# First head's keys and gathered values: the order of their loads among the stores of q

## The chip, the cores and the metric

The kernel runs on the 8 cores of one Trainium2 chip. Each core runs the same program on its own part of the tokens, and no core sends data to another. The time is device microseconds of one execution, that of the slowest core.

## What is computed

One layer of a hybrid encoder. The input is normalised and goes through one projection, whose columns are the attention's q, k, v and gate, and a Fourier branch with its gate. q and k are normalised per head and rotated in their first quarter; each head attends over three dilated windows, which are merged by their softmax denominators. The gated branches are joined, projected and added to the input. Cut to the part that matters:

```python
proj = jnp.einsum('bsd,de->bse', h, w_in)
q, k, v, g_a, u_f, g_f = jnp.split(proj, [A, 2 * A, 3 * A, 4 * A, 4 * A + F], axis=-1)
q = _partial_rope(_rmsnorm(q.reshape(B, S, N_HEADS, HEAD_DIM), q_norm_gain))
k = _partial_rope(_rmsnorm(k.reshape(B, S, N_HEADS, HEAD_DIM), k_norm_gain))
...
attn = _dilated_attention(q, k, v).reshape(B, S, A)   # windows (128, 1), (512, 4), (2048, 16)
attn = attn * jax.nn.silu(g_a.astype(jnp.float32))
four = _fourier_mix(u_f, w_fourier) * jax.nn.silu(g_f.astype(jnp.float32))
mix = jnp.concatenate([attn, four], axis=-1).astype(x.dtype)
return x + jnp.einsum('bse,ed->bsd', mix, w_out)
```

## The kernel before

Every core owns 2048 tokens and also reads 1024 neighbouring tokens for keys and values. The program is written out by hand per engine (TensorE, ScalarE, VectorE, GpSimd = POOL, SyncE = SP), and semaphores alone order the engines.

**Projection.** The projection is a list of 225 items (`ITEMS`), each one PSUM bank of 128x512 results from 16 matmuls (line 850 where tokens are the moving operand). There are four banks (`NA`), so TensorE may run four items ahead of their eviction. The last 32 items are q: unit by unit, head by head, four blocks of tokens each; `FIRST_Q` is the number of the first of them, 193, called F below. A q item is evicted in steps. ScalarE squares it (L1122), TensorE sums the squares by a matmul with ones (L922), ScalarE makes the factor (L1158, L1161), VectorE multiplies the bank by it into one of five buffers `ot` (L1334) and prepares half of the rotation (L1345, L1346), POOL does the other half and adds them in place (L743, L746). SP then stores the buffer to DRAM (`QS`, L549). The buffer of item n is that of item n + 5, so VectorE waits before L1334 until the store of five items earlier has landed.

**SP's program.** `sp_proj` is one loop over the items; in step n it stores item n - 2 where that is a q or k item. SP takes its steps in order, and every load and store of this stage goes through its one queue. In step `FIRST_Q + 2`, after the store of item F, it waits until all earlier stores have landed and then issues what the first head and the first pair of heads need from DRAM: kT (1 MB of keys, L591), 17 tiles of values in plain order (`sp_load_v1`, L611, 1088 KB), five loads of values gathered with stride 4 (`sp_load_v4`, L616, 256 KB each) and two with stride 16 (`sp_load_v16`, L624, 1 MB each). In step `FIRST_Q + 9` it loads qT (L598).

**Attention.** It starts when the last q item is stored. Per head there are 24 score blocks (L939, L943) and 24 value blocks (L978, L980), three behind the scores. The first head's blocks 0 to 7 read the plain values, block 8 on the gathered ones with stride 4, block 10 on those with stride 16. SP loads the next head's keys and the next pair's values during the attention, by the same functions.

Of the kernel before, what the change touches and what calls it, by code (L numbers as in the profile page):

```python
# [125 lines left out]
FIRST_Q = min(it.n for it in ITEMS if it.kind == "q")  # L126
# [54 lines left out]
def stored_before(n):  # L181
    out = [0] * NO
    for it in ITEMS[:n]:
        out[it.ot] = it.ot_before + it.stores
    return out
# [92 lines left out]
def build(debug=False):  # L278
# [32 lines left out]
    with ExitStack() as st:  # L311
        sem = lambda name: st.enter_context(nc.semaphore(name))

        def SB(stack, name, shape, dt):
            return stack.enter_context(nc.sbuf_tensor("sb_" + name, shape, dt))
# [55 lines left out]
        with ExitStack() as sM:  # L371
            mixA = SB(sM, "mixA", [128, 8, NT], BF16)
            TB0 = SB(sM, "TB0", [128, 16, 512], BF16)
            with ExitStack() as s2:
                VA1 = SB(s2, "VA1", [128, 32, 256], BF16)
                VA = [SB(s2, "VA0", [128, 32, 256], BF16), VA1]
# [10 lines left out]
                VB = [VB0, SB(s2, "VB1", [128, 37, 256], BF16)]  # L387
# [40 lines left out]
        d_v4 = [sem("d_v4%d" % i) for i in range(2)]  # L428
        d_v16 = [sem("d_v16%d" % i) for i in range(2)]
# [74 lines left out]
        def v_rows(pair, first, n):  # L504
            c0 = 256 * (pair % 2)
            return VR[pair // 2, first:first + n, c0:c0 + 256]
# [3 lines left out]
        def sp_load_x(h, block, quarter):  # L510
            n = 4 * block + quarter
            if 6 <= n < 16:
                h.wait_ge(s_h, n - 6 + 1)
            elif 16 <= n < 20:
                h.wait_ge(s_h, n - 4 + 1)
            elif 20 <= n < 24:
                h.wait_ge(s_wu, 2 if n < 22 else 3)
            elif n >= 24:
                h.wait_ge(s_h, n - NXQ + 1)
            h.dma_start(out=xq[x_slot(n)][:], in_=x_t[block, quarter].rearrange("p (c t) -> p c t", c=4)  # L520
                        ).then_inc(d_xq[x_slot(n)], 16)

        def sp_load_wu(h, r):

            if r == 0:
                h.wait_ge(s_h, 12)
            elif r < 3:
                h.wait_ge(s_h, 16 + 2 * r)
            else:
                h.wait_ge(s_wu, 1)  # L530
            for ab, slot in enumerate(WU_STAGE[r]):
                h.dma_start(out=xq[slot][:], in_=w_u[r, ab].rearrange("p (c t) -> p c t", c=4)
                            ).then_inc(d_xq[slot], 16)

        def sp_store_item(h, it):
            if it.qk:
                h.wait_ge(s_rot, it.q + 1)
            else:
                h.wait_ge(s_evA, it.freed[1])
            src = ot[it.ot][:]  # L540
            if it.kind == "x":
                h.dma_start(out=US[32, 0:1, :], in_=ot[it.ot][0:1, :]).then_inc(d_ot[it.ot], 16)
                return
            if it.kind == "r":
                h.dma_start(out=US[it.us], in_=src).then_inc(d_ot[it.ot], 16)
                return
            tsl = slice(512 * it.b, 512 * it.b + 512)
            if it.kind == "q":
                h.dma_start(out=QS[it.head, :, tsl], in_=src).then_inc(d_ot[it.ot], 16)  # L549
            elif it.kind == "ga":  # L550
                h.dma_start(out=GAS[it.head, :, tsl], in_=src).then_inc(d_ot[it.ot], 16)
            elif it.kind == "gf":
                h.dma_start(out=GFS[it.head, :, tsl], in_=src).then_inc(d_ot[it.ot], 16)
            elif it.kind == "v":
                at = 512 * it.b + 128 * it.tile + (1024 if it.own else 0)
                h.dma_start(out=VR[it.half, at:at + 128, :], in_=src).then_inc(d_ot[it.ot], 16)
                if not it.own:
                    h.dma_start(out=VR[it.half, at + 3072:at + 3200, :], in_=src).then_inc(d_ot[it.ot], 16)
            else:
                if it.own:  # L560
                    at = 1024 + 512 * it.b
                    h.dma_start(out=KS[it.head, :, at:at + 512], in_=src).then_inc(d_ot[it.ot], 16)
                else:
                    h.dma_start(out=KS[it.head, :, tsl], in_=src).then_inc(d_ot[it.ot], 16)
                    at = 3072 + 512 * it.b
                    h.dma_start(out=KS[it.head, :, at:at + 512], in_=src).then_inc(d_ot[it.ot], 16)

        def sp_proj(h):
            for n in range(N_IT + 2):
                for block, quarter in X_LOADS.get(n, []):  # L570
                    sp_load_x(h, block, quarter)
                if n in WU_LOADS:
                    sp_load_wu(h, WU_LOADS[n])
                if n == FIRST_QK - 2:

                    h.wait_ge(s_h, 4 * N_XB)
                    h.dma_start(out=cosT[:], in_=rope_d[0]).then_inc(d_rope, 16)
                    h.dma_start(out=sinT[:], in_=rope_d[1]).then_inc(d_rope, 16)
                if n == FIRST_QK + 16:
                    h.dma_start(out=mk[:], in_=masks_d).then_inc(d_mk, 16)  # L580
                    h.dma_start(out=csm[:], in_=csm_d).then_inc(d_csm, 16)
                if n < N_IT and not ITEMS[n].qk:
                    sp_store_item(h, ITEMS[n])
                if n >= 2 and ITEMS[n - 2].qk:
                    sp_store_item(h, ITEMS[n - 2])
                if n == FIRST_Q + 2:

                    h.wait_ge(s_acc, FIRST_Q)
                    for o, stores in enumerate(stored_before(FIRST_Q)):
                        h.wait_ge(d_ot[o], 16 * stores)  # L590
                    h.dma_start(out=kT[0][:], in_=KS[0]).then_inc(d_hk[0], 16)  # L591
                    sp_load_v1(h, 0)
                    sp_load_v4(h, 0)
                    sp_load_v16(h, 0)
                if n == FIRST_Q + 9:
                    for o, stores in enumerate(stored_before(FIRST_Q + 4)):
                        h.wait_ge(d_ot[o], 16 * stores)
                    h.dma_start(out=qT[0][:], in_=QS[0]).then_inc(d_hq[0], 16)  # L598
# [9 lines left out]
        def sp_load_v1(h, pair):  # L608
            if pair >= 2:
                h.wait_ge(s_pv, 2 * N_BLOCKS * (pair - 1))  # L610
            h.dma_start(out=VB[pair % 2][:, 0:17, :], in_=v_rows(pair, 960, 2176).rearrange("(i p) c -> p i c", p=128)  # L611
                        ).then_inc(d_v1[pair % 2], 16)

        def sp_load_v4(h, pair):
            for i in range(5):
                h.dma_start(out=VB[pair % 2][:, 17 + i:37:5, :],  # L616
                            in_=v_rows(pair, 768 + 512 * i, 512).rearrange("(p r) c -> p r c", r=4)
                            ).then_inc(d_v4[pair % 2], 16)

        def sp_load_v16(h, pair):  # L620
            if pair >= 2:
                h.wait_ge(s_pv, 2 * N_BLOCKS * (pair - 1))
            for i in range(2):
                h.dma_start(out=VA[pair % 2][:, i:32:2, :],  # L624
                            in_=v_rows(pair, 2048 * i, 2048).rearrange("(p r) c -> p r c", r=16)
                            ).then_inc(d_v16[pair % 2], 16)

        def sp_program(h):
            for quarter in range(4):
# [9 lines left out]
            sp_load_x(h, 1, 0)  # L639
            sp_load_x(h, 1, 1)  # L640
            sp_proj(h)

            h.wait_ge(s_acc, N_IT)
# [950 lines left out]
```

## Time and profile before

| | us |
|---|---|
| median of 3 runs (lowest to highest) | 1455.33 (1452.94 to 1455.75) |
| the profiled execution | 1455.71 |
| its span on the slowest core, core 5 | 1454.0 |
| spans of cores 2 and 7 | 1453.3, 1452.7 |
| spans of the five other cores | 1438.9 to 1448.9 |
| TensorE busy (matmuls), share of the span | 1300.8 (89%) |
| VectorE, ScalarE, POOL busy | 851.6, 514.2, 394.9 |

All rows are from that one execution; times in a timeline run from the span's start. "Idle" in brackets is the time in which the engine did nothing before this instruction, and behind it stands what ended that time. Issue times of SP (SPq) are the time that SP's instruction took, landing is the time from issue until the data had arrived.

### The profile page before, as it was taken

The numbers are of one execution on the slowest core, as the hardware profiler recorded it, in microseconds if no ns is written. First come the engines' busy times: TensorE is split into PE (matmuls) and PEld (weight loads), VectorE is DVE, ScalarE is ACT, GpSimd is POOL, SyncE is SP. The second block draws the span as 40 slices with busy tenths as digits, with TensorE's granted clock in tenths as the row PEclk, the third lists the DMA queues.
The fourth block names the chain that finished last, engine by engine and source line by source line (L and its number), as shares of the span: only waits on it lengthen the run. The fifth ranks groups of instructions, "written<-read, shape, count | busy, mean of one in ns | idle before, by whom it ended". The sixth has DMA issues, their size and how long they took to land.

```text
span 1454.0 us, 22301 instructions; the slowest of 8 cores (1438.9 to 1454.0 us)
## 1 busy us (share of the span) xinstructions
PE 1300.8 (89%) x6838; PEld 630.9 (43%) x6838; DVE 851.6 (59%) x1056; ACT 514.2 (35%) x903; POOL 394.9 (27%) x286
## 2 busy tenths in 40 slices
PE   1789996998969693999999989979999988999998
PEld 0334442443434341444444434446666643444444
DVE  5367789676997952478885038876766625212121
ACT  3344411324233243344443143447877733000000
POOL 1000024021341300167775037763333320000000
PEclk9889998999989897999999999989999999999999
DMA  9966492060623349433334561126685599545545
GB/s 196 260 169 211 160 289 66 26 182 26 171 62 115 92 105 204 102 73 92 73 80 110 130 168 52 38 91 205 202 240 189 194 224 149 152 154 150 157 148 145
DMA packets 129971, 205.42 MB, mean 141 GB/s; under 512 B 9538, under 2 KB 99396, under 8 KB 119108
## 3 DMA queue, kind: packets, MB, share of 16 engines
q1 hardware_dynamic: 108708, 169.92, 37.7%
q0 software_dynamic: 21152, 34.10, 15.9%
q8 instruction: 61, 1.00, 0.3%
q14 instruction: 50, 0.41, 0.1%
HBM read 187.74 MB, written 50.33 MB: 164 GB/s over the span
## 4 chain that ended last, share of the span: by engine, by line
PE 65%; DVE 14%; DMA 9%; issue 4%; SPq 3%; ACT 2%; POOL 1%; DVEq 0%; ACTq 0%; POOLq 0%
PE ps_pacc L850 21%; PE ps_py L1091 15%; PE ps_pacc L846 10%; PE ps_pacc L895 7%; DMA sb_xq<-x_t 4%; PE ps_pnum L978 2%; PE ps_pden L980 2%; PE ps_psc L943 2%; PE ps_psc L939 2%; DMA VR<-sb_ot 2%; DMA sb_TB<-dft 2%; DVE sb_hTb L1232 1%; DVE sb_t L1270 1%; DVE sb_t L1269 1%; DVE sb_t L1271 1%
## 5 line engine op out<-in xcount | busy, mean ns | idle before, releaser
L850 PE MATMUL ps_pacc<-sb_hTa,sb_wbf 128*128 128x512 bf16 x2048 | 456.5, 381 | 7.3 <-DVE sb_ot L1334 7.3
L850 PEld LDWEIGHTS ps_pacc<-sb_hTa,sb_wbf 128*128 128x128 bf16 x2048 | 201.0, 98 | 252.6 <-issue 13.4
L1401 DVE TENSOR_TENSOR sb_yo<-ps_py,sb_xr 128x512 f32<-128x512 f32 x64 | 44.3, 692 | 180.1 <-PE ps_py L1091 149.1
L1219 DVE TENSOR_TENSOR sb_xacc<-sb_xacc,sb_sqb 128x512 f32<-128x512 f32 x140 | 99.8, 713 | 67.1 <-ACT sb_sqb L1105 54.9
L1185 ACT ACTIVATE sb_PT<-ps_psc 128x512 bf16<-128x512 f32 x192 | 111.0, 595 | 48.3 <-PE ps_psc L943 48.3
L746 POOL TENSOR_TENSOR sb_ot<-sb_t 64x512 bf16<-64x512 f32 x80 | 101.9, 1273 | 95.4 <-DVE sb_t L1346 95.0
L1091 PE MATMUL ps_py<-sb_wo,sb_mixA 128*128 128x512 bf16 x512 | 122.6, 383 | 3.1 <-DVE sb_mixF L1394 3.1
L1105 ACT ACTIVATE sb_sqb<-sb_xq 128x512 f32<-128x512 f32 x160 | 90.5, 626 | 96.2 <-DVE sb_xacc L1215 59.0
L710 POOL DMA_DIRECT2D sb_wbf<-w_in x24 | 13.5, 564 | 408.4 <-PE ps_pacc L850 263.8
L743 POOL TENSOR_TENSOR sb_t<-sb_ot,sb_cosT 64x512 f32<-64x512 bf16 x80 | 110.6, 1382 | 46.4 <-DVE sb_ot L1334 46.2
L1091 PE MATMUL ps_py<-sb_wo,sb_mixF 128*128 128x512 bf16 x512 | 121.0, 379 | 0.0
L895 PE MATMUL ps_pacc<-sb_wbf,sb_hTb 128*128 128x512 bf16 x256 | 68.1, 413 | 47.7 <-DVE sb_hTb L1293 30.3
L1129 ACT CAST sb_ot<-ps_pacc 128x512 bf16<-128x512 f32 x80 | 46.6, 584 | 173.4 <-PE ps_pacc L846 78.9
L846 PE MATMUL ps_pacc<-sb_wbf,sb_hTa 128*128 128x512 bf16 x448 | 103.2, 392 | 4.7 <-DVE sb_hTa L1232 4.7
L1122 ACT ACTIVATE sb_sq<-ps_pacc 128x512 bf16<-128x512 f32 x80 | 47.8, 597 | 161.4 <-PE ps_pacc L850 161.4
L1346 DVE TENSOR_TENSOR sb_t<-sb_ot,sb_sinT 32x512 f32<-32x512 bf16 x80 | 92.1, 1151 | 1.1
L1131 ACT ACTIVATE sb_ot<-ps_pacc 128x512 bf16<-128x512 f32 x64 | 38.1, 596 | 148.8 <-PE ps_pacc L850 142.0
L1345 DVE TENSOR_TENSOR sb_t<-sb_ot,sb_sinT 32x512 f32<-32x512 bf16 x80 | 83.0, 1038 | 2.5
L939 PE MATMUL ps_psc<-sb_mk,sb_ident 128*128 128x512 bf16 x192 | 74.4, 387 | 6.8 <-DVE sb_ot L1334 4.7
L1091 PEld LDWEIGHTS ps_py<-sb_wo,sb_mixA 128*128 128x128 bf16 x512 | 50.3, 98 | 64.7 <-issue 5.3
L1091 PEld LDWEIGHTS ps_py<-sb_wo,sb_mixF 128*128 128x128 bf16 x512 | 50.2, 98 | 60.7 <-issue 0.6
L1334 DVE SCALAR_TENSOR_TENSOR sb_ot<-ps_pacc,sb_qg_t,sb_rs 128x512 bf16<-128x512 f32 x32 | 24.0, 751 | 87.2 <-ACT sb_rs L1161 74.2
(124 smaller groups left out, 1862.0 us busy)
## 6 DMA issues: line engine op xcount, KB each, us to landing
sb_xq<-x_t SPq DMA_DIRECT2D x40, 1024.0 KB, 10.5
sb_wbf<-w_in POOLq DMA_DIRECT2D x24, 1024.0 KB, 12.1
sb_xr<-x_own SPq DMA_DIRECT2D x64, 256.0 KB, 3.6
y<-sb_yo SPq DMA_DIRECT2D x64, 256.0 KB, 3.2
VR<-sb_ot SPq DMA_DIRECT2D x64, 128.0 KB, 2.7
sb_xq<-w_u SPq DMA_DIRECT2D x8, 1024.0 KB, 10.3
KS<-sb_ot SPq DMA_DIRECT2D x64, 128.0 KB, 2.1
sb_kT<-KS SPq DMA_DIRECT2D x8, 1024.0 KB, 6.8
```

The source lines that it names most:

```text
L743: h.tensor_tensor(out=t1[p][:], in0=ot[it.ot][0:64, :], in1=cosT[:, tsl], op=ALU.mult).then_inc(s_t1, 1)
L746: h.tensor_tensor(out=ot[it.ot][0:64, :], in0=t1[p][:], in1=t2[p][:], op=ALU.add).then_inc(s_rot, 1)
L846: m = h.matmul(pacc[a][:].rearrange("p (u e) -> p u e", u=2), lhsT=src[:, c, 128 * it.tile:128 * it.tile + 128], rhs=wbf[:, s0:s0 + 2, c, ...
L850: m = h.matmul(pacc[a][:], lhsT=wbf[:, sl, c, 128 * it.sub:128 * it.sub + 128], rhs=src[:, c, :], start=c == 0, stop=c == 15)
L895: m = h.matmul(acc.rearrange("p (u e) -> p u e", u=2), lhsT=lhsT, rhs=wbf[:, side:side + 2, c, :], start=c == 0, stop=c == 15)
L939: h.matmul(psc[n % NPS][:], lhsT=ident[:], rhs=mk[:, block["mask"]:block["mask"] + 512], start=True, stop=False)
L1091: m = h.matmul(py[n % 4][:], lhsT=(mixA if c < 8 else mixF)[:, c % 8, 128 * t:128 * t + 128], rhs=wt[:, c, :], start=c == 0, stop=c == 15)
L1105: h.activation(out=sqb[m % NSQ][:], in_=xq[x_slot(n)][:, m % 4, :], func=AF.Square).then_inc(s_xs, 1)
L1185: h.activation(out=PT[n % NP][:], in_=psc[n % NPS][:], func=AF.Exp, scale=ATT_SCALE).then_inc(s_pt, 1)
L1219: h.tensor_tensor(out=acc[:], in0=acc[:], in1=sqb[m % NSQ][:], op=ALU.add).then_inc(s_xh, 1)
L1345: h.tensor_tensor(out=t2[it.q % NS][0:32, :], in0=ot[it.ot][32:64, :], in1=sinT[32:64, tsl], op=ALU.mult)
L1346: h.tensor_tensor(out=t2[it.q % NS][32:64, :], in0=ot[it.ot][0:32, :], in1=sinT[0:32, tsl], op=ALU.mult).then_inc(s_t2, 1)
```

## The change

The nine loads stay the same, and so do their semaphores and the waits in front of the first. Their places in SP's loop change. In step `FIRST_Q + 2` only the plain values are loaded. kT is loaded in step `FIRST_Q + 4`. The five loads with stride 4 are issued one per step in steps `FIRST_Q + 11` to `FIRST_Q + 15`, the two with stride 16 in steps `FIRST_Q + 16` and `FIRST_Q + 17`, each behind that step's store. qT stays in step `FIRST_Q + 9`. `sp_load_v4` and `sp_load_v16` are cut into functions for one part each; the later pairs of heads use them as before.

```diff
                     h.wait_ge(s_acc, FIRST_Q)
                     for o, stores in enumerate(stored_before(FIRST_Q)):
                         h.wait_ge(d_ot[o], 16 * stores)
+                    sp_load_v1(h, 0)
+                if n == FIRST_Q + 4:
                     h.dma_start(out=kT[0][:], in_=KS[0]).then_inc(d_hk[0], 16)
-                    sp_load_v1(h, 0)
-                    sp_load_v4(h, 0)
-                    sp_load_v16(h, 0)
+                if FIRST_Q + 11 <= n < FIRST_Q + 16:
+                    sp_load_v4_part(h, 0, n - FIRST_Q - 11)
+                if FIRST_Q + 16 <= n < FIRST_Q + 18:
+                    sp_load_v16_part(h, 0, n - FIRST_Q - 16)
                 if n == FIRST_Q + 9:
                     for o, stores in enumerate(stored_before(FIRST_Q + 4)):
                         h.wait_ge(d_ot[o], 16 * stores)
...
+        def sp_load_v4_part(h, pair, i):
+            h.dma_start(out=VB[pair % 2][:, 17 + i:37:5, :],
+                        in_=v_rows(pair, 768 + 512 * i, 512).rearrange("(p r) c -> p r c", r=4)
+                        ).then_inc(d_v4[pair % 2], 16)
...
+        def sp_load_v16_part(h, pair, i):
+            h.dma_start(out=VA[pair % 2][:, i:32:2, :],
+                        in_=v_rows(pair, 2048 * i, 2048).rearrange("(p r) c -> p r c", r=16)
+                        ).then_inc(d_v16[pair % 2], 16)
```

## Rows read from the trace of the kernel before

**Rows 1.** By core: span from first to last instruction, mean clock

```profile
core 2: 1453.3 us, clock 0.961
...
core 5: 1454.0 us, clock 0.958
...
core 7: 1452.7 us, clock 0.961
```

**Rows 2.** The chain that ended last, core 5: start us, us, what

```profile
849.39 5.09 SPq L616
...
866.29 6.80 DMA QS<-sb_ot
```

**Rows 3.** Timeline of SP, core 5: start us, us, engine, line, operation

```profile
846.77 0.32 SPq L549 DMA_DIRECT2D QS<-sb_ot  x1
847.46 0.32 SPq L591 DMA_DIRECT2D sb_kT<-KS  x1
...
849.39 10.47 SPq L616 DMA_DIRECT2D sb_VB<-VR  x5
859.90 6.28 SPq L624 DMA_DIRECT2D sb_VA<-VR  x2
866.29 17.88 SPq L549 DMA_DIRECT2D QS<-sb_ot  x7
```

**Rows 4.** Timeline of POOL, ScalarE and VectorE, core 5; in brackets: idle, releaser

```profile
849.20 1.27 POOL L746 TENSOR_TENSOR sb_ot<-sb_t 64x512 bf16<-64x512 f32 x1 [1.38 <-DVE sb_t L1346]
...
860.68 0.63 ACT L1161 ACTIVATE sb_rs<-sb_rs 128x512 f32<-128x512 f32 x1
...
873.18 0.75 DVE L1334 SCALAR_TENSOR_TENSOR sb_ot<-ps_pacc,sb_qg_t,sb_rs 128x512 bf16<-128x512 f32 x1 [12.81 <-DMA QS<-sb_ot]
```

**Rows 5.** Timeline of TensorE, core 5: two items before the gap, the one after

```profile
859.41 3.62 PE L850 MATMUL ps_pacc<-sb_hTa,sb_wbf 128*128 128x512 bf16 x16
...
863.08 3.62 PE L850 MATMUL ps_pacc<-sb_hTa,sb_wbf 128*128 128x512 bf16 x16
...
874.18 6.10 PE L850 MATMUL ps_pacc<-sb_hTa,sb_wbf 128*128 128x512 bf16 x16 [7.28 <-DVE sb_ot L1334]
```

**Rows 6.** Stretches, core 5: length, busy by engine (count), clock, DMA share, GB/s

```profile
866.00:881.00 15.00, 7.72 (x26) 2.75 (x24) 7.62 (x9) 2.28 (x5) 4.83 (x4) 0.66 0.52 151
881.00:957.00 76.00, 76.00 (x354) 34.48 (x353) 63.58 (x63) 35.46 (x63) 55.95 (x43) 1.00 0.13 44
```

**Rows 7.** Timeline of TensorE at the same gap, on cores 2, 4 and 7

```profile
873.53 6.04 PE L850 MATMUL ps_pacc<-sb_hTa,sb_wbf 128*128 128x512 bf16 x16 [5.45 <-DVE sb_ot L1334]
...
866.78 5.16 PE L850 MATMUL ps_pacc<-sb_hTa,sb_wbf 128*128 128x512 bf16 x16 [5.61 <-DVE sb_ot L1334]
...
872.05 6.39 PE L850 MATMUL ps_pacc<-sb_hTa,sb_wbf 128*128 128x512 bf16 x16 [6.77 <-DVE sb_ot L1334]
```

**Rows 8.** Timeline of one late item of the q stage, core 5

```profile
948.46 0.75 DVE L1334 SCALAR_TENSOR_TENSOR sb_ot<-ps_pacc,sb_qg_t,sb_rs 128x512 bf16<-128x512 f32 x1 [0.64 <-ACT sb_rs L1161]
...
955.31 1.27 POOL L746 TENSOR_TENSOR sb_ot<-sb_t 64x512 bf16<-64x512 f32 x1 [0.69 <-DVE sb_t L1346]
```

**Rows 9.** Lines 616 and 624, core 5: issue ns least/median/longest; landing

```profile
L616 SPq DMA_DIRECT2D sb_VB<-VR x20: 664/897/8227, 849.4 to 1069.8; - x20
...
DMA to landing us min/median/max: 5.6/6.9/12.7
...
L624 SPq DMA_DIRECT2D sb_VA<-VR x8: 1602/3120/5530, 859.9 to 1072.8; - x8
...
DMA to landing us min/median/max: 9.6/10.9/14.2
```

**Rows 10.** DMA issues of core 5: KB each, median us to landing

```profile
QS<-sb_ot SPq DMA_DIRECT2D x32, 128.0 KB, 1.7
```

**Rows 11.** First reads of the loaded tiles, core 5: ns, first and last start

```profile
L943 PE MATMUL ps_psc<-sb_qT,sb_kT x160: 219/272/421, 963.8 to 1135.4; 128*128 128x256 bf16 x96, 128*128 128x128 bf16 x64
...
L978 PE MATMUL ps_pnum<-sb_PT,sb_VA x256: 219/219/219, 981.5 to 1152.6; 128*128 128x128 bf16 x128
```

More of the change, by code:

```diff
@@ L612, in sp_load_v1 @@
                         ).then_inc(d_v1[pair % 2], 16)
+        def sp_load_v4_part(h, pair, i):
+            h.dma_start(out=VB[pair % 2][:, 17 + i:37:5, :],
+                        in_=v_rows(pair, 768 + 512 * i, 512).rearrange("(p r) c -> p r c", r=4)
+                        ).then_inc(d_v4[pair % 2], 16)
         def sp_load_v4(h, pair):
             for i in range(5):
-                h.dma_start(out=VB[pair % 2][:, 17 + i:37:5, :],
-                            in_=v_rows(pair, 768 + 512 * i, 512).rearrange("(p r) c -> p r c", r=4)
-                            ).then_inc(d_v4[pair % 2], 16)
+                sp_load_v4_part(h, pair, i)
+        def sp_load_v16_part(h, pair, i):
+            h.dma_start(out=VA[pair % 2][:, i:32:2, :],
+                        in_=v_rows(pair, 2048 * i, 2048).rearrange("(p r) c -> p r c", r=16)
+                        ).then_inc(d_v16[pair % 2], 16)
         def sp_load_v16(h, pair):
@@ L623, in sp_load_v16 @@
             for i in range(2):
-                h.dma_start(out=VA[pair % 2][:, i:32:2, :],
-                            in_=v_rows(pair, 2048 * i, 2048).rearrange("(p r) c -> p r c", r=16)
-                            ).then_inc(d_v16[pair % 2], 16)
+                sp_load_v16_part(h, pair, i)
         def sp_program(h):
```

## The prediction

> **What bounds the kernel now.** I read the view by core first, since the time is that of the slowest core. In the profiled execution that is core 5 with 1454.0 us, just ahead of cores 2 and 7 [rows 1]; the other five lie between 1438.9 and 1448.9 (the table). The run took 1455.71 us, so 1.71 us lie around the span; the median of the three runs is 1455.33, which is 0.38 below the profiled one. Then the page: TensorE is busy for 89% of the span, so what is to be won lies in its gaps, and the chain of waits says which gaps count. In the stage of the q heads the chain leaves TensorE: it runs through SP's issues of lines 616 and 624 and then through the landing of a store to QS [rows 2]. That stretch is where the diff is.
>
> The timeline of SP shows the mechanism. SP issues the first q store, then kT, one load for VB from line 611, five from line 616 and two for VA from line 624, back to back; only then comes the next q store [rows 3]. Call the first q item F. The sum of item F+1 is ready in its buffer when POOL ends at 849.20 + 1.27 = 850.47, but SP issues its store at 866.29, 15.8 us late, and it lands 6.80 us later, at 873.09 [rows 2 to 4]. There are five ot buffers, so VectorE's eviction of item F+6 needs that one back. ScalarE has its factor ready at 860.68 + 0.63 = 861.31; VectorE begins at 873.18, 11.9 us late, and its line says that it waited for that DMA [rows 4]. TensorE has four PSUM banks ahead of VectorE, which hides part: it idles 7.28 us, so 11.9 - 7.28 = 4.6 us were covered. The 16 matmuls after the gap take 6.10 us against 3.62 before it [rows 5]; the granted clock is a mean 0.66 of full in the stretch around them, a mix of its two levels of 1.2 and 2.4 GHz, and 1.00 after it [rows 6]. The gap costs core 5 7.28 + 6.10 - 3.62 = **9.76 us**.
>
> The same pair of numbers on core 2 gives 5.45 + 6.04 - 3.62 = 7.87, on core 7 6.77 + 6.39 - 3.62 = 9.54; there are eight such gaps, and the least is core 4's, 5.61 + 5.16 - 3.62 = 7.15 [rows 7].
>
> **The change part by part.** It adds and removes no instruction: the same nine loads go out on the same queue, in another order. No wait is added; the waits in front of the first loads stay where they are, now ahead of line 611's load alone.
>
> What is **taken away** is the burst. After the store of F, SP now issues only the load of line 611, in at most 849.39 - 847.46 = 1.9 us (that is kT with it), where the burst held it from 847.46 to 866.29, 18.8 us [rows 3]. The store of F+1 is ready 850.47 - 846.77 = 3.70 us after that of F, so SP is back in time and the gap loses its cause. On the path to the end this is worth the whole gap, since TensorE did nothing else in it, and what follows (q's tail, the attention, the output) starts from semaphores that move along with it.
>
> What is **moved**: kT goes behind two more q stores, some 7.3 us later; the qT load is now ahead of the gathers; the five loads of line 616 come one per item after the stores of F+9 to F+13, and the two of line 624 after those of F+14 and F+15. Each has a store queued behind it on SP, and behind that store an ot buffer for which VectorE waits. The cost is what such a store is late beyond its cover. For the cover I take a late item: VectorE begins it at 948.46, POOL ends its sum at 955.31 + 1.27 = 956.58, 8.12 us on; the buffer is needed again five items later, 5 x 3.67 = 18.35 us, so a store may land 18.35 - 8.12 = 10.2 us after it is ready before VectorE waits [rows 8], and 10.2 + 4.6 = **14.8 us** before TensorE does. (3.67 us is from start to start of two items, 859.41 to 863.08 [rows 5].)
>
> SP's own price: a load of line 616 takes 0.66 to 8.23 us to issue, a load of line 624 1.60 to 5.53 [rows 9]. In the burst the seven took 10.47 + 6.28 = 16.75 us, 2.39 each, and seven stores at 0.32 add 2.2: 19.0 us, against 7 x 3.67 = 25.7 us in which they are now spread [rows 3]. So SP keeps up even at the burst's prices; I expect the lower ones, as the DMA engines are 13% busy in this stretch [rows 6].
>
> The dearest place is the pair of line 624, a megabyte each. At the medians (3.12 us to issue, 10.9 to land [rows 9]) the second goes out 3.67 us after the first and lands at 14.6; a store behind it, ready at 6.98 after the first, lands by 14.6 + 1.7 (a QS store's median landing [rows 10]) = 16.3, or 9.3 us after it is ready: inside VectorE's 10.2. At the longest of both (5.53 and 14.2) the second part goes out at 5.93, the store lands at 5.93 + 14.2 + 1.7 = 21.8, which is 14.8 us after it is ready, just at TensorE's limit. The lower end is 0, since a load cannot give TensorE time that it was not losing; the upper end is one gap as now, 9.76. I take **0**, by the medians and by 2.39 us as the mean issue.
>
> Who reads the loads later? kT is first read at 963.80, VA at 981.5 [rows 11]. In core 5's times the last gather goes out near 846.77 + 15 x 3.67 = 901.8 and lands by 916, some 55 us before its first read even when that moves up by 9.8. Cost 0, and without that cover it would be the wait itself.
>
> A rule of the Trainium skill speaks against the move: "DMA: Bandwidth & Descriptors", section "Rules for kernel authors", wants a DMA issued early and its semaphore waited on late. Here the late first read leaves the 55 us above, so by this rule too the sum would lose nothing as long as that holds.
>
> **The sum.** Core 5: 1454.0 - 9.8 = 1444.2. Core 7: 1452.7 - 9.5 = 1443.2. Core 2: 1453.3 - 7.9 = **1445.4**. The others gain at least 7.1 and are under 1448.9 - 7.1 = 1441.8. So core 2 is the slowest now and the gain is 1454.0 - 1445.4 = 8.6 us, not core 5's 9.8. The profiled execution would take 1447.1, the median 1455.33 - 8.6 = **1446.7 us**. I also take the rest of the q stage at its 3.67 us per item: TensorE is busy for all of the 76 us after the gap at full clock [rows 6], so a longer run without the gap shows no sign of costing clock.
>
> **The rivals.** (1) *A smaller gap at the two parts of line 624.* If both take the longest issue seen for any gather, 8.23 us, the second goes out at 8.6, a store behind it lands at 8.6 + 14.2 + 1.7 = 24.5, 17.5 us after it is ready. TensorE idles 2.7 us, plus the 2.5 of the slower item after a gap: 1446.7 + 5.2 = 1451.9. For it: the burst's own first load of line 616 took 5.09 us [rows 2]. Against it: that was behind kT and line 611's load, two megabytes.
>
> (2) *Slower: SP falls behind over all seven gathers.* If each held SP for 8.23 us, SP would be 7 x (8.23 + 0.32 - 3.67) = 34.2 us late at the last; TensorE would idle 34.2 + 1.7 - 14.8 = 21.1 and lose 2.5 more: 1446.7 + 23.6 = 1470.3. It decides from a mean issue of 6.1 us: 7 x (6.1 + 0.32 - 3.67) + 1.7 - 14.8 + 2.5 = 8.6, the whole gain. For it: single issues reach 8.23 [rows 9]. Against: the mean in the burst is 2.39, and the long ones stand in bursts.
>
> (3) *No change: the stores are held by transfers, not by SP.* If the store of F+1 was late because the DMA engines had five megabytes to move, a load ahead of it in the queue delays it wherever SP puts it, and the stall comes back at the gathers with its present size: 1455.3. For it: 6.80 of the 22.6 us are landing, and the share of DMA is 52% in the stretch of the gap [rows 6]. Against: 15.8 of the 22.6 us passed before SP issued the store at all [rows 3, 4]. The Trainium skill leans to this rival: "DMA: Bandwidth & Descriptors", section "Issuing engines are not separate DMA queues", calls the time to issue a DMA usually small beside the DMA itself. Here five issues took 10.47 us against a median landing of 6.9, so the trace disagrees with it in a burst.
>
> (4) *The gain is given back later*, by a transfer in the attention or the output that does not move along. The program has SP's later loads behind stores and semaphores of the same stages; I found none with a time of its own. It would give 1455.3 too.
>
> **How the numbers follow.** Forecast 0.81, rival 1 0.08, rival 2 0.04, rivals 3 and 4 together 0.07. A measurement of this kernel can tell about 0.2%, 2.9 us, from no change; 1451.9 is still 3.4 faster. So faster 0.89, same 0.07, slower 0.04. The forecast's own range: the lowest run less core 5's whole gap, 1452.94 - 9.8 = 1443.1, up to the highest run less the least gap, 1455.75 - 7.15 = 1448.6. For the bound of the pair of line 624 I go half way to rival 1's time above that: 1443.0 to 1450.5.
>
> **What would show it.** Right: the store of F+1 is issued within a few us of 850.5 on core 5's clock; VectorE's idle time in the q stage no longer names a DMA; TensorE has no gap of over 1 us between q items; SP's issues of lines 616 and 624 are near 0.7 and 1.6 us; core 2 or 5 is slowest. Wrong: a gap after F+20 behind the two VA loads (rival 1), SP late at the end of the q stage (rival 2), the same 9.8 us gap a few items later (rival 3), or no gap and an unchanged span (rival 4). A V load that lands after 965 would break the cost of 0 for the move.

## The result and the profile after

The median of the seven executions was 1449.44 us, against 1454.79 us for the kernel before in the same comparison. In some executions the cores of a die show a lower granted clock and the time is longer; without these, four executions of the changed kernel, 1444.79 to 1449.44 us, stand against six of the kernel before, 1452.94 to 1455.75. Their ratio is **0.9946**, 95% interval 0.9932 to 0.9960, or 7.9 us less of 1454.79. The forecast was 1446.7 of 1455.33, a ratio of 0.9941 and inside that interval. A second comparison, told below, gave 0.9931 (0.9913 to 0.9949). The profiled execution took 1449.44 us, the longest of the four.

The view by core of the changed kernel is the counterpart of [rows 1]. Core 5 has fallen to 1441.8; the slowest is now core 3.

```profile
core 0: 1447.0 us, clock 0.962
...
core 3: 1447.7 us, clock 0.960
...
core 5: 1441.8 us, clock 0.962
```

SP's timeline on core 3 is the counterpart of [rows 3]. After the store of F, SP issues the load of line 614 (the former 611) and is free; the store of F+1, the first of the two in the next line, goes out at 851.38. Further down are the first load of line 618 (the former 616) and both of line 627 (the former 624).

```profile
847.61 0.32 SPq L549 DMA_DIRECT2D QS<-sb_ot  x1
848.29 0.84 SPq L614 DMA_DIRECT2D sb_VB<-VR  x1
851.38 4.09 SPq L549 DMA_DIRECT2D QS<-sb_ot  x2
855.52 0.42 SPq L593 DMA_DIRECT2D sb_kT<-KS  x1
...
881.88 0.59 SPq L618 DMA_DIRECT2D sb_VB<-VR  x1
...
900.33 0.53 SPq L627 DMA_DIRECT2D sb_VA<-VR  x1
...
904.35 0.53 SPq L627 DMA_DIRECT2D sb_VA<-VR  x1
```

POOL's timeline on the same core: the sum of F+1 ends at 850.04 + 1.26 = 851.30, so its store goes out 0.08 us after it is ready, where it was 15.8 us late on core 5 of the kernel before [rows 3, 4].

```profile
850.04 1.26 POOL L755 TENSOR_TENSOR sb_ot<-sb_t 64x512 bf16<-64x512 f32 x1 [1.38 <-DVE sb_t L1355]
```

VectorE's waits on core 3 from 838 to 950 us (who waits for whom, us in total, times, longest): every wait of an eviction is for ScalarE's factor, none for a DMA as the 12.81 us in [rows 4]. (The longest, 53.5 us, is the one before the first q item.) On every core it begins each item but the last within 0.6 us of that factor being ready, where item F+6 was 10.1 to 11.9 us late on the cores of the kernel before.

```profile
DVE sb_ot L1343 <- ACT sb_rs L1170: 78.4, 30, 53.5
```

The stretches of core 3, in the columns of [rows 6]: TensorE is busy for all of each, at a granted clock of 1.00, also while the two large loads move (881 to 911).

```profile
849.00:860.00 11.00, 11.00 (x52) 4.96 (x51) 6.56 (x10) 5.14 (x9) 7.15 (x6) 1.00 0.75 224
860.00:880.00 20.00, 20.00 (x94) 9.11 (x93) 15.19 (x17) 9.80 (x18) 11.92 (x10) 1.00 0.21 66
881.00:911.00 30.00, 30.00 (x141) 13.60 (x140) 24.90 (x26) 13.72 (x24) 21.70 (x18) 1.00 0.53 148
```

What can be measured best is the **q stage**, from the first to the last sum-of-squares matmul of the q items. TensorE's timeline, first core 5 of the kernel before, then core 3 of the changed kernel:

```profile
837.18 0.38 PE L922 MATMUL ps_pss<-sb_sq,sb_ones 128*128 128x512 bf16 x1
...
958.34 0.38 PE L922 MATMUL ps_pss<-sb_sq,sb_ones 128*128 128x512 bf16 x1 [0.78 <-ACT sb_sq L1122]
```

```profile
838.01 0.38 PE L931 MATMUL ps_pss<-sb_sq,sb_ones 128*128 128x512 bf16 x1
...
949.24 0.38 PE L931 MATMUL ps_pss<-sb_sq,sb_ones 128*128 128x512 bf16 x1 [0.78 <-ACT sb_sq L1131]
```

That is 958.34 - 837.18 = 121.16 us before and 949.24 - 838.01 = 111.23 after. Over the eight cores it was 118.56 to 121.16 (mean 119.94), and is 111.23 to 111.24 on every core: the gap is gone on all of them, 8.7 us on the mean.

### The profile page after: what moved, and what is told of

Read it like the earlier page. It is cut to its first block, busy times and chain, and to the rows that moved or that the text cites. A ratio compares the mean times of both kernels' runs of the same rounds, so it can differ in the third digit from the quotient of the medians.

```text
span 1447.7 us, 22301 instructions; the slowest of 8 cores (1434.7 to 1447.7 us)
## 1 busy us (share of the span) xinstructions
PE 1300.4 (90%) x6838; PEld 630.9 (44%) x6838; DVE 851.0 (59%) x1056; ACT 513.9 (36%) x903; POOL 390.6 (27%) x286
## 3 DMA queue, kind: packets, MB, share of 16 engines
q0 software_dynamic: 21152, 34.10, 15.8%
## 4 chain that ended last, share of the span: by engine, by line
PE 66%; DVE 14%; DMA 10%; issue 4%; ACT 2%; SPq 2%; POOL 1%; DVEq 0%; ACTq 0%; POOLq 0%
PE ps_pacc L859 22%; PE ps_py L1100 15%; PE ps_pacc L855 8%; PE ps_pacc L904 7%; DMA sb_xq<-x_t 4%; PE ps_pnum L987 2%; PE ps_pden L989 2%; PE ps_psc L952 2%; PE ps_psc L948 2%; DMA sb_TB<-dft 2%; DMA VR<-sb_ot 2%; DVE sb_hTb L1241 1%; DVE sb_t L1279 1%; DVE sb_t L1278 1%; DVE sb_t L1280 1%
## 5 line engine op out<-in xcount | busy, mean ns | idle before, releaser
L989 PE MATMUL ps_pden<-sb_PT,sb_ones 128*128 128x512 bf16 x192 | 73.3, 382 | 0.0
## 6 DMA issues: line engine op xcount, KB each, us to landing
sb_wbf<-w_in POOLq DMA_DIRECT2D x24, 1024.0 KB, 12.4
```

The source lines that it names most:

```text
L989: h.matmul(den[:], lhsT=ones[:], rhs=PT[n % NP][:], start=block["first"], stop=block["last"]).then_inc(s_pv, 1)
```

## The experiments

Each diff is against the changed kernel. "Rest" is the time from the last sum-of-squares matmul to the end of a core's span. The total moves by some us from one execution to the next, with the start of the stage and the rest, so the q stage decides unless a ratio is given. Of burst_mid the total says nothing: on its slowest core, core 7, the q stage began at 859.6 us, 19 us later than on any core of the kernel before or the changed one.

| kernel | q stage, least to longest core | rest, mean (longest) | time |
|---|---|---|---|
| before | 118.56 to 121.16 | 493.6 (496.2) | 1455.71 |
| changed | 111.23 to 111.24 | 493.4 (498.5) | 1449.44 |
| hold_only | 114.23 to 115.93 | 494.4 (497.7) | 1453.74 |
| pool_queue | 111.23 to 111.24 | 494.3 (501.4) | 1451.44 |
| burst_mid | 119.05 to 120.75 | 494.9 (502.2) | 1473.00 |
| burst_v4 | 111.23 to 111.24 | 493.0 (495.5) | 1447.08 |
| burst_v4_one | 112.29 to 115.33 | 494.2 (498.0) | 1450.15 |
| late | 111.23 to 111.24 | 500.7 (505.8) | 1453.88 |
| after_again | 111.23 to 111.24 | 492.9 (495.6) | ratio 0.9931 (0.9913 to 0.9949) |
| burst_v4_t | 111.23 to 111.24 | 494.7 (499.0) | ratio 0.9937 (0.9923 to 0.9951) |
| table_first | 111.23 to 111.24 | 490.9 (491.5) | ratio 0.9898 (0.9881 to 0.9915) |

### SP held by a wait alone

```diff
+                if n == FIRST_Q + 3:
+                    h.wait_ge(s_acc, FIRST_Q + 10)
```

> The changed kernel with its loads spread, and SP held by a wait alone: ahead of the store of item F+1 it waits until TensorE has finished item F+9, which is when the burst of the kernel before let go of SP (866.2 to 866.7 us on core 5's clock). Measure: the q stage from the first to the last sum-of-squares matmul, 111.24 us without a gap and 118.6 to 121.2 (mean 119.9) in the kernel before. Theory (SP's hold delays the store, and the load queue behind it adds the landing): the store goes out as late as before but lands in 1.7 us instead of 6.8, so VectorE is 7.2 us late instead of 11.9, TensorE idles 7.2 - 4.6 = 2.6 us and may lose up to 2.5 more at a lower clock: 113.8 to 116.4. Rival (the transfers delay the stores, SP's hold is nothing): 111.2, no gap.

SP's timeline on core 2: between the stores of F and F+1 there are 20 us.

```profile
848.78 0.32 SPq L549 DMA_DIRECT2D QS<-sb_ot  x1
...
868.84 0.80 SPq L549 DMA_DIRECT2D QS<-sb_ot  x2
```

TensorE's timeline at the gap, cores 0, 2, 4 and 6:

```profile
861.40 5.30 PE L861 MATMUL ps_pacc<-sb_hTa,sb_wbf 128*128 128x512 bf16 x16 [2.84 <-DVE sb_ot L1345]
...
871.76 4.94 PE L861 MATMUL ps_pacc<-sb_hTa,sb_wbf 128*128 128x512 bf16 x16 [2.84 <-DVE sb_ot L1345]
...
870.51 3.61 PE L861 MATMUL ps_pacc<-sb_hTa,sb_wbf 128*128 128x512 bf16 x16 [2.83 <-DVE sb_ot L1345]
...
860.63 3.61 PE L861 MATMUL ps_pacc<-sb_hTa,sb_wbf 128*128 128x512 bf16 x16 [2.84 <-DVE sb_ot L1345]
```

A late store alone makes a gap: the one load between the two stores, that of the plain values, had landed long before the second, which landed in 1.8 us. TensorE idled 2.83 or 2.84 us on every core, where 2.6 was expected from 7.2 us of lateness less 4.6 of cover, and the stage is 114.2 to 115.9 us. The expectation of no gap falls. But this is less than half of what the burst cost: the gap's total is 3.0 to 4.7 us here, mean 4.2, and 7.3 to 9.9 there, mean 8.7. And the wait held SP for longer than the burst did. It was sized by core 5 of the kernel before, the core with the longest hold; here the two stores are 20.1 us apart on every core, there 14.9 to 19.5. Core 3 of the kernel before has the shortest hold and the longest landing (SP's timeline, then a line of its chain that ended last, then VectorE's eviction of item F+6):

```profile
839.67 0.32 SPq L549 DMA_DIRECT2D QS<-sb_ot  x1
...
854.56 14.63 SPq L549 DMA_DIRECT2D QS<-sb_ot  x5
```

```profile
854.56 10.59 DMA QS<-sb_ot
```

```profile
865.24 0.75 DVE L1334 SCALAR_TENSOR_TENSOR sb_ot<-ps_pacc,sb_qg_t,sb_rs 128x512 bf16<-128x512 f32 x1 [11.98 <-DMA QS<-sb_ot]
```

So the time from the store of F to the landing of F+1, the hold and the landing together, is 24.5 to 26.3 us on the eight cores of the kernel before and 21.9 here. How the two add up is worked out below, with the lengths of a burst.

### The same gathers from another queue

```diff
-                if FIRST_Q + 11 <= n < FIRST_Q + 16:
-                    sp_load_v4_part(h, 0, n - FIRST_Q - 11)
-                if FIRST_Q + 16 <= n < FIRST_Q + 18:
-                    sp_load_v16_part(h, 0, n - FIRST_Q - 16)
...
+                if n == FIRST_Q + 2:
+                    h.wait_ge(s_acc, FIRST_Q)
+                    for o, stores in enumerate(stored_before(FIRST_Q)):
+                        h.wait_ge(d_ot[o], 16 * stores)
+                    for i in range(5):
+                        h.dma_start(out=VB[0][:, 17 + i:37:5, :],
+                                    in_=v_rows(0, 768 + 512 * i, 512).rearrange("(p r) c -> p r c", r=4)
+                                    ).then_inc(d_vp[0], 16)
+                    for i in range(2):
+                        h.dma_start(out=VA[0][:, i:32:2, :],
+                                    in_=v_rows(0, 2048 * i, 2048).rearrange("(p r) c -> p r c", r=16)
+                                    ).then_inc(d_vp[1], 16)
```

The first diff is in SP's loop, the second in POOL's, ahead of the rotation of item F; the value blocks of the first head wait on the new semaphores.

> The seven gathered loads go out at once at the start of the q stage, as in the kernel before, but from POOL's queue; kT and line 614's load stay on SP as in the changed kernel. The same 3.25 MB move at the same time, and SP is not held. Theory (SP's hold): POOL issues at some 0.6 us each as it does the weights, 4 us, inside the cover of 10 us; the stores go out on time, q stage 111.2 us. If POOL needs over 1.5 us each, it is held itself and a gap comes from its sums, not from the stores. Rival (transfers): the stores share the DMA engines with the same bytes, and a gap near that of before comes back, 118 to 121.

POOL's timeline on core 2: five loads of line 781 in 3.73 us and two of line 785 in 2.31.

```profile
834.14 3.73 POOL L781 DMA_DIRECT2D sb_VB<-VR  x5 [29.62 <-PE ps_pacc L868]
837.86 2.31 POOL L785 DMA_DIRECT2D sb_VA<-VR  x2
```

The busy share of the DMA engines from 834 to 874 us, one digit per us (9 is 90% or more), and the landing of the q stores over the whole stage:

```profile
DMA  0009699999999999999949699400210030003000
```

```profile
DMA to landing us min/median/max: 1.7/1.7/5.8
```

The engines are 90% busy or more from 839 to 854 us, and the stores of F at 846.8 and of F+1 at 850.6 go out into that; the slowest q store that the trace shows lands in 5.8 us. No gap: 111.24 us on every core. With SP free, the store of F+1 took 4.1 to 5.8 us to land where the median of a q store is 1.7, and VectorE's cover takes that. What this run leaves open is a store behind the loads in the same queue, where the landing took 6.8 to 10.6 us in the kernel before. The match in time is not exact either: within the stage POOL issued the gathers some 15 us earlier than SP did in the kernel before.

### The burst at another place

```diff
-                    sp_load_v1(h, 0)
-                if n == FIRST_Q + 4:
+                if n == FIRST_Q + 11:
                     h.dma_start(out=kT[0][:], in_=KS[0]).then_inc(d_hk[0], 16)
+                    sp_load_v1(h, 0)
+                    sp_load_v4(h, 0)
+                    sp_load_v16(h, 0)
```

All nine loads go out in one step, and the spread loads are taken out.

> All eight loads but qT in one burst as in the kernel before, but in the step of item F+11, some 33 us into the stage. Theory: the gap is the burst's, wherever it stands; q stage 118 to 121 us with one gap some 33 us later than in the kernel before. Rival (the gap belongs to the start of the q stage, where VectorE, POOL and the stores have only begun): 111 to 114.

SP's timeline and the gap on TensorE's, core 1:

```profile
874.39 9.29 SPq L616 DMA_DIRECT2D sb_VB<-VR  x5
883.72 6.74 SPq L625 DMA_DIRECT2D sb_VA<-VR  x2
890.55 5.31 SPq L549 DMA_DIRECT2D QS<-sb_ot  x4
```

```profile
899.84 5.42 PE L857 MATMUL ps_pacc<-sb_hTa,sb_wbf 128*128 128x512 bf16 x16 [7.55 <-DVE sb_ot L1341]
```

The gap is back, 33 us later: it begins 63 us after the stage's first sum-of-squares matmul on cores 0 and 1, where it was 30 us before. Over the eight cores it costs 7.8 to 9.5 us, mean 8.6, as before (7.3 to 9.9, mean 8.7). So the gap goes with the burst and not with the start of the stage.

### How long a burst may be

First kT, the plain values and the five loads of line 616 in the burst, only the two large ones spread:

```diff
-                    sp_load_v1(h, 0)
-                if n == FIRST_Q + 4:
                     h.dma_start(out=kT[0][:], in_=KS[0]).then_inc(d_hk[0], 16)
-                if FIRST_Q + 11 <= n < FIRST_Q + 16:
-                    sp_load_v4_part(h, 0, n - FIRST_Q - 11)
+                    sp_load_v1(h, 0)
+                    sp_load_v4(h, 0)
```

> kT, the plain values and the five loads of line 616 in one burst at the old place; only the two megabyte loads of line 624 stay spread. SP is held 12.4 us instead of 18.8. Theory with a cover (14.8 us before TensorE feels a late store, 15.4 for item F+1): the store goes out at 860.0 on core 5's clock, lands in 3 to 6.8 us, TensorE idles 0 to 0.9 and up to 2.5 for the clock: q stage 111.2 to 114.6. Rival without a cover (the gap is in proportion to the hold): 8.7 x 12.4 / 18.8 = 5.7, 117.

SP's timeline, core 4, and VectorE's eviction of item F+6 there:

```profile
850.56 8.42 SPq L616 DMA_DIRECT2D sb_VB<-VR  x5
859.09 12.65 SPq L549 DMA_DIRECT2D QS<-sb_ot  x6
```

```profile
863.85 0.75 DVE L1341 SCALAR_TENSOR_TENSOR sb_ot<-ps_pacc,sb_qg_t,sb_rs 128x512 bf16<-128x512 f32 x1 [1.44 <-DMA QS<-sb_ot]
```

The store of F+1 is 859.09 - 852.53 = 6.6 us late (POOL's sum ended at 851.27 + 1.26) and VectorE does wait for it, but only 1.44 us here; over the eight cores it begins 0.5 to 1.9 us after ScalarE's factor is ready. TensorE has no gap on any core. Seven of the nine loads stand in a burst here for nothing.

Then one of the two large loads back in:

```diff
                     sp_load_v4(h, 0)
+                    sp_load_v16_part(h, 0, 0)
...
+                if n == FIRST_Q + 16:
+                    sp_load_v16_part(h, 0, 1)
```

This diff is against the kernel before it.

> As burst_v4, with one of the two loads of line 624 put back into the burst. SP is held about 12.4 + 2.1 = 14.5 us, 2 to 4 us longer than in burst_v4, whose q stage was 111.24 us. Theory with a cover: in burst_v4 VectorE was 0.4 to 1.5 us late and TensorE had 4.6 us of cover, so a store 2 to 4 us later makes VectorE 2 to 6 us late and the gap 0 to 1.5 us, plus up to 2.5 for the clock: q stage 111.2 to 115. Rival (the gap is in proportion to the load that comes back): half of 8.7, 115.6.

TensorE's timeline at the gap on cores 0, 4 and 6; then, on core 0, ScalarE's factor of item F+6 and VectorE's eviction of it:

```profile
867.07 5.24 PE L858 MATMUL ps_pacc<-sb_hTa,sb_wbf 128*128 128x512 bf16 x16 [2.31 <-DVE sb_ot L1342]
...
861.22 3.61 PE L858 MATMUL ps_pacc<-sb_hTa,sb_wbf 128*128 128x512 bf16 x16 [1.86 <-DVE sb_ot L1342]
...
868.57 3.61 PE L858 MATMUL ps_pacc<-sb_hTa,sb_wbf 128*128 128x512 bf16 x16 [0.89 <-DVE sb_ot L1342]
```

```profile
858.54 0.63 ACT L1169 ACTIVATE sb_rs<-sb_rs 128x512 f32<-128x512 f32 x1
```

```profile
866.07 0.75 DVE L1342 SCALAR_TENSOR_TENSOR sb_ot<-ps_pacc,sb_qg_t,sb_rs 128x512 bf16<-128x512 f32 x1 [7.86 <-DMA QS<-sb_ot]
```

TensorE idles 0.9 to 2.3 us, and the gap's total is 1.0 to 4.1 us on the eight cores, seven of them under 2.1. In proportion, half of the burst's 8.7 us would be 4.4 on all. So the cost begins past a cover: 0, then 1 to 4, then 8.7 us. On core 0 the factor was ready at 858.54 + 0.63 = 859.17 and VectorE began 6.90 us later; TensorE idled 2.31, so 4.59 us were covered.

The same reading on every core of these runs gives one account (us; "apart" is the time between SP's issues of the stores of F and F+1, "late" the time from ScalarE's factor of item F+6 to VectorE's eviction of it):

| kernel | apart | landing of F+1 | together | late | TensorE idle |
|---|---|---|---|---|---|
| before | 14.9 to 19.5 | 6.8 to 10.6 | 24.5 to 26.3 | 10.1 to 11.9 | 5.5 to 7.3 |
| hold_only | 20.1 | 1.8 | 21.9 | 7.4 | 2.8 |
| burst_v4_one | 11.0 to 13.9 | 6.9 to 9.6 | 19.9 to 21.4 | 5.5 to 6.9 | 0.9 to 2.3 |
| burst_v4, burst_v4_t | 10.0 to 12.4 | 4.3 to 5.6 | 14.9 to 17.7 | 0.5 to 3.3 | 0 |
| pool_queue | 3.8 | 4.1 to 5.8 | 7.9 to 9.5 | 0.2 | 0 |
| changed | 3.8 | 3.6 to 5.2 | 7.4 to 8.9 | 0.2 | 0 |

In the first four rows "late" is "together" less 14.45 us on every core, to 0.01, and the idle time is "late" less 4.59 wherever there is one. So the gap begins when the store of F+1 lands over 14.45 + 4.59 = 19.0 us after that of F was issued, and SP's hold and the landing behind the loads count the same. As an estimate from these numbers, the holds of the kernel before with a landing of 1.8 us would have left TensorE 0.7 to 2.3 us of idle time on cores 1, 5, 6 and 7 and none on the other four; there it took both parts of the burst. The step from burst_v4 to burst_v4_one shows the landing at work: the one load more adds 1.4 us to the time between the stores and 3.6 to the landing, on the mean of the cores.

### The loads too late

```diff
-                if FIRST_Q + 11 <= n < FIRST_Q + 16:
-                    sp_load_v4_part(h, 0, n - FIRST_Q - 11)
-                if FIRST_Q + 16 <= n < FIRST_Q + 18:
-                    sp_load_v16_part(h, 0, n - FIRST_Q - 16)
+                if n == N_IT + 1:
+                    sp_load_v4(h, 0)
+                    sp_load_v16(h, 0)
```

> The changed kernel with the seven gathered loads moved further, behind the last store of q; the plain values and kT stay. This prices the cover that the move used up: in the changed kernel the last gather goes out some 55 us before its first read. Theory: q stage still 111.24 us. The last q store goes out some 13 us after the stage's last sum-of-squares matmul and VA is first read some 23 us after it; seven loads in a burst take 16.8 us of SP and the last lands some 11 us later, so TensorE waits 12 to 18 us for VB and VA, plus up to 3 at a lower clock: from the stage's end to the end 505 to 514 us, where the changed kernel has 493.4 on the mean of its cores. Rival (the loads are read late enough anyway): 493 to 496.

SP's timeline and TensorE's waits on core 2:

```profile
962.00 4.29 SPq L617 DMA_DIRECT2D sb_VB<-VR  x5
966.33 5.79 SPq L626 DMA_DIRECT2D sb_VA<-VR  x2
```

```profile
PE ps_pnum L986 <- DMA sb_VA<-VR: 5.2, 1, 5.2
...
PE ps_pnum L986 <- DMA sb_VB<-VR: 2.1, 1, 2.1
```

TensorE waits 7.3 us there, and the rest is 500.7 us on the mean, 7.2 more than in the changed kernel. The direction was right, the size too high: 12 to 18 us were expected from the burst's 16.8 us on SP, and the seven loads took 4.29 + 5.79 = 10.1 us with no kT and no plain values ahead of them. The expectation also added a whole landing behind SP's burst, but landing counts from the start of the issue: the last load landed 12.5 us after its issue began, of which SP was held for 5.1. So the move is free only as long as the loads land before their first read.

### Timed, and the same rule once more

`after_again` is the changed kernel, `burst_v4_t` the kernel burst_v4. `table_first` takes up what set the slowest core in the changed kernel. TensorE's wait on core 3 of the changed kernel, after 1165 us:

```profile
PE ps_pt L1020 <- DMA sb_TB<-dft: 5.5, 1, 5.5
```

This wait for the third transform table was 0 to 4.4 us on the cores of the kernel before and 0 to 5.5 in the changed one. SP issues the table behind four loads of x_own; the exchange:

```diff
-            for n in range(NX):
-                sp_load_xr(h, n)
             h.wait_ge(s_T, 8)
             h.dma_start(out=TB[0][:], in_=dft_d[:, 32:48, :]).then_inc(d_TB[0], 16)
+            for n in range(NX):
+                sp_load_xr(h, n)
```

> The changed kernel once more, timed beside the others of this call. Theory: every q stage is 111.24 us long, the time about 1445 to 1447 us where the kernel before has 1453 to 1456, a ratio of 0.993 to 0.996. Rival (the gain is partly given back later): stages of 111.24 us, but from the last sum-of-squares matmul to the end over 495 us on the mean of the cores, where the kernel before has 493.6.

> kT, the plain values and the five loads of line 616 in a burst at the old place, only the two of line 624 spread: the same kernel as burst_v4, timed. Theory (a cover, and the two big loads alone went past it): the same time as the changed kernel within its interval, 1445 to 1447 us. Rival (each load moved out of the burst gives its share): 2 to 5 us above the changed kernel.

> The changed kernel with one more exchange in SP's program, after the attention: the reload of the transform table (line 692, 2 MB) goes ahead of the four first loads of x_own (1 MB, 8.6 us of SP's time on core 3). In the changed kernel TensorE waits 0 to 5.5 us for that table, most on the slowest core. Theory (what stands ahead of a transfer in SP's queue delays it): the table is issued 1.4 us earlier and lands with 1 MB less ahead of it, the wait falls by 3 to 5 us on the cores that have it, 1441 to 1444 us. Rival (the table is held by the 6 MB of w_out that POOL loads beside it): the wait falls by under 1.5 us and the time stays within 0.1% of the changed kernel.

SP's timeline on core 3, first in the changed kernel (loads of x_own, then the table), then in table_first; and the one wait for the table that is left in table_first, core 1's:

```profile
1156.23 8.56 SPq L708 DMA_DIRECT2D sb_xr<-x_own  x4
1164.89 2.19 SPq L692 DMA_DIRECT2D sb_TB<-dft  x1
```

```profile
1163.66 0.33 SPq L690 DMA_DIRECT2D sb_TB<-dft  x1
1164.05 6.92 SPq L708 DMA_DIRECT2D sb_xr<-x_own  x4
```

```profile
PE ps_pt L1020 <- DMA sb_TB<-dft: 0.8, 1, 0.8
```

The changed kernel repeats, 0.9931, and its rest, 492.9 us, is no longer than before. burst_v4_t does not differ from it within the intervals (0.9937), so spreading the smaller loads brings nothing that can be measured; what counts is that the two large ones leave the burst. table_first is faster than both kernels: 0.9898. Its interval (0.9881 to 0.9915) overlaps that of the changed kernel by 0.0002, but the cause is measured too. On core 3 the table leaves 1.2 us earlier and no longer lands behind a megabyte; on the eight cores the wait is at most 0.8 us where it was at most 4.4 in after_again, and the longest rest falls from 495.6 to 491.5 us.

## Why the prediction held, and where it did not

- **The gap and its cause held.** The store of F+1 was late by SP's hold and by its landing behind the loads, 15.8 and 6.80 us on core 5 as the prediction read them; the table above shows that the two add up, and burst_mid that the gap moves with the burst. The prediction took the split from core 5, where the hold is the longest of all and the landing the shortest; on the other cores the landing, 7.5 to 10.6 us, counts for more. The change gave back the whole gap on each core, as the sum had it: 9.93 us between core 5's stage before and core 3's after, where the sum had 9.76.
- **The cover held.** 4.6 us between VectorE's lateness and TensorE's idling was the estimate from core 5; it is 4.59 or 4.60 on every core with a gap, in the kernel before, hold_only and burst_v4_one.
- **A term that was mis-sized:** the new places of the gathers. The step took 3.12 us of issue and 10.9 of landing for the loads of line 624; they took 0.53 to issue each (SP's timeline of core 3, in the first section) and 7.3 to land. The DMA issues of core 3 from 899 to 920 us (count, KB each, median us to landing), and the landing of its q stores:

```profile
sb_VA<-VR SPq DMA_DIRECT2D x2, 1024.0 KB, 7.3
```

```profile
DMA to landing us min/median/max: 1.7/1.8/4.8
```

The trace has the landing of 26 of the 32 q stores of a core: none of core 3 took over 4.8 us and none of any core over 5.4, and VectorE's starts above leave no room for a later one. So the cost of 0 stood with room to spare. For the same reason rivals 1 and 2 had no ground: a mean issue of 6.1 us was the point of rival 2, and the mean of the seven was under 0.6.
- **The step that failed is which core ends last.** The sum kept the spans of one execution and took each core's own gap from them, so core 2 was to be slowest and the gain 8.6 us. The slowest was core 3, whose gain was to be enough to keep it under 1441.8, and the profiled spans fell by 1454.0 - 1447.7 = 6.3 us. In the four executions of the ratio the slowest core was 3, 5, 0 and 6. By stages, core 5 before against core 3 after: the q stage begins at 838.01 instead of 837.18 (+0.8), lasts 111.23 instead of 121.16 (-9.9), and the rest is 498.46 instead of 495.66 (+2.8). The first and the last of these move from execution to execution on every core (the stage began at 828 to 838 us before and 831 to 840 after), and in the rest the wait for the transform table is 5.5 us instead of 3.7. That 8.6 came near is luck: as a difference of two cores' spans in one execution it has no reason to repeat, but it is also close to the mean gap of 8.7. The upper bound of the range has a slip without effect: half way from 1448.6 to 1451.9 is 1450.3, not 1450.5.
- **Rival 3** (transfers, not SP) falls in what it forecast, a gap of the present size at the gathers: there is none, and pool_queue moves the same gathers at once without one. Its ground was in part right, as the landing behind the loads is needed for most of the gap. **Rival 4** falls: the mean rest is 493.6 before and 493.4 and 492.9 after.
- **The two rules.** The Trainium skill, "DMA: Bandwidth & Descriptors", section "Rules for kernel authors", asks for early issue and a late wait. late agrees with it, 7.2 us lost once the loads land after their first read; the kernel before shows the other side, 8.7 us lost because a store stood behind the early loads. The same page, section "Issuing engines are not separate DMA queues", calls the issue short beside the transfer: for the spread loads of line 624 the trace agrees (0.53 against 7.3 us). In the burst it does not: issues took up to 8.23 us for line 616, median landing 6.9 [rows 9]. The prediction's own figure against it compared the issue of five loads, 10.47 us, with the landing of one; by the load it is 2.1 against 6.9.

## What to carry to other kernels

Look at what stands behind a load on its queue before asking whether the load itself is early or late: a store whose buffer comes round in a few items has a cover that can be read off the trace, and a burst of loads ahead of it, its time on the issuing engine and the longer landing behind it together, may use that cover up and no more. Load in pieces no longer than that, each before its first read by more than its landing, and put the transfer that is waited for next ahead of those that are not. When the time is the slowest core's, measure the stage itself on every core; the spans of a single execution do not say which core will be last in the next.

## What the runs showed that was not expected

- What SP spent on issuing a load went by what had gone out just before it, more than by its size. The loads of line 624, a megabyte each, took 1.60 to 5.53 us within bursts [rows 9] and 0.53 us when spread; a load of line 618 with a quarter of the bytes took 0.53 to 0.59. Nor is every issue in a burst long: in burst_v4_one the single load of line 626, right behind the seven others, took 0.69 to 0.90 on the eight cores. There the store behind it paid with its landing.
- The same idle time of TensorE did not cost the same clock. In hold_only all eight cores idled 2.83 or 2.84 us. The item behind took 3.61 us on cores 4 and 6, where the granted clock from 860 to 875 us was 1.00 (2.4 GHz), and 4.94 to 5.30 on the other six; on cores 0 and 2 the clock of the same stretch was 0.89, so partly the lower level of 1.2 GHz. In burst_v4_one the items behind idle times of up to 1.86 us all took 3.61, the one behind 2.31 us took 5.24. The 2.5 us that the rivals of the prediction added for the clock after any gap was too much for these.
- Four loads of x_own of 256 KB each, ahead of a table in SP's queue, cost the whole kernel something like half as much as the gap of the q stage: from 0.9931 to 0.9898 is 0.33%, and the change itself brought 0.69% in that comparison, each ratio with an interval of 0.18% to either side.
